# Six weight units of a transformer's first block by seven products of halves (Strassen's scheme, one level)

### What does this kernel compute?

```python
h = rmsnorm(x, pre_norm_g[l])                          # 256 x 1024
proj = jnp.einsum('bsd,de->bse', h, w_in[l])           # w_in 1024 x 6144
q, k, v, g_attn, x_lru, g_lru = jnp.split(proj, SPLIT_POINTS, axis=-1)
o = diff_attention(qh, kh, vh, lam)
...
xc = causal_depthwise_conv(x_lru, conv_w[l], conv_b[l])
hr = rg_lru(xc, ...)                                   # two gates from xc, then a scan
```

### What was edited?

The six units q0, q1, k0, k1, v0 and v1 are each split into halves of the contraction, of the columns and of the tokens, and computed as seven products of halves (Winograd's form of Strassen's scheme). VectorE makes four sums of the token halves once. GpSimd makes four sums of 128 x 1024 per unit out of the loaded weights. TensorE makes seven products of 4 x 2 (q, k) or 4 (v) matmuls, two of them on top of one that is kept in its bank. ScalarE copies seven partial results of 128 x 256 per unit, and VectorE joins them with five sums. The rest of the diff merges a few semaphores.

```diff
+SEVEN = ["q0", "q1", "k0", "k1", "v0", "v1"]
...
+        token_sums = [a.rearrange("p (k n) -> p k n", n=P) for a in
+                      (early[:, 0:HALF], early[:, HALF:D], diag[:, :], nq[:, 2 * D:2 * D + HALF])]
+
+        def weight_sums(n):
+
+            blocks = (spare[:, 0:D], spare[:, D:2 * D], spare[:, 2 * D:3 * D]) if n % 2 == 0 \
+                else (spare[:, 3 * D:4 * D], nq[:, 0:D], nq[:, D:2 * D])
+            return [b.rearrange("p (k n) -> p k n", k=4) for b in blocks]
+
+        def parts_of(n):
+
+            home = (sm, tail)[n % 2]
+            return [home[:, i * SEQ:(i + 1) * SEQ] for i in range(7)]
...
+            for n, name in enumerate(SEVEN):
+                w, (t1, t2, t4) = slot(UNIT_AT[name]), weight_sums(n)
+                top, bottom, left, right = slice(0, 4), slice(4, 8), slice(0, SEQ), slice(SEQ, 2 * SEQ)
+                pool.wait_ge(unit_ready[ring_slot(UNIT_AT[name])], 16 * LOAD_OF[UNIT_AT[name]])
+                if n >= 2:
+                    pool.wait_ge(s["unit_used"], UNIT_AT[SEVEN[n - 2]] + 1)
+                nc.gpsimd.tensor_tensor(t1, w[:, top, right], w[:, top, left], ALU.subtract)\
+                    .then_inc(s["weights_summed"], 1)
+                pool.wait_ge(s["weights_summed"], 4 * n + 1)
+                nc.gpsimd.tensor_tensor(w[:, top, right], w[:, bottom, right], w[:, top, right], ALU.subtract)\
+                    .then_inc(s["weights_summed"], 1)
+                nc.gpsimd.tensor_tensor(t2, w[:, bottom, right], t1, ALU.subtract).then_inc(s["weights_summed"], 1)
+                pool.wait_ge(s["weights_summed"], 4 * n + 3)
+                nc.gpsimd.tensor_tensor(t4, w[:, bottom, left], t2, ALU.subtract).then_inc(s["weights_summed"], 1)
...
+                if outs[0] == OUT_AT["ga0"]:
+                    pe.wait_ge(s["part_copied"], 7 * (len(SEVEN) - 1) + 5)
+                elif outs[0] >= 2:
...
+            def seven_products(name):
+
+                n = SEVEN.index(name)
+                w, (t1, t2, t4) = take_unit(name), weight_sums(n)
+                outs[0] += 1
+                banks = pp[:, :, :, 0:SEQ].rearrange("p a b n -> p (a b) n")
+                s1, s2, s3, s4 = token_sums
+                first, second = slice(0, P), slice(P, 2 * P)
+                top, bottom, left, right = slice(0, 4), slice(4, 8), slice(0, SEQ), slice(SEQ, 2 * SEQ)
+
+                def product(bank, tokens, weights, start=False):
+
+                    out = banks[:, bank, :]
+                    for k in range(4):
+                        if name in ("v0", "v1"):
+                            ins = nc.tensor.matmul(out, tokens[:, k, :], weights[:, k, :],
+                                                   start=start and k == 0, stop=(k == 3), skip_group_check=True)
+                            continue
+                        for c in range(2):
+                            ins = nc.tensor.matmul(out[:, c * P:(c + 1) * P], weights[:, k, c * P:(c + 1) * P],
+                                                   tokens[:, k, :], start=start and (k, c) == (0, 0), stop=(k == 3),
+                                                   skip_group_check=True)
+                    return ins
+
+                if n == 0:
+                    pe.wait_ge(s["proj_moved"], OUT_AT["xl0"] + 1)
+                else:
+                    pe.wait_ge(s["part_copied"], 7 * (n - 1) + 5)
+                product(0, h3[:, top, first], w[:, top, left], True).then_inc(s["product_made"], 1)
+                product(1, h3[:, bottom, first], w[:, bottom, left], True).then_inc(s["product_made"], 1)
+                pe.wait_ge(s["tokens_summed"], 4)
+                pe.wait_ge(s["weights_summed"], 4 * n + 2)
+                if n == 0:
+                    pe.wait_ge(s["proj_moved"], OUT_AT["xl1"] + 1)
+                else:
+                    pe.wait_ge(s["part_copied"], 7 * (n - 1) + 7)
+                product(2, s3, w[:, top, right], True).then_inc(s["product_made"], 1)
+                product(3, s1, t1, True).then_inc(s["product_made"], 1)
+                pe.wait_ge(s["weights_summed"], 4 * n + 3)
+                pe.wait_ge(s["part_copied"], 7 * n + 1)
+                product(0, s2, t2).then_inc(s["product_made"], 1)
+                pe.wait_ge(s["weights_summed"], 4 * n + 4)
+                pe.wait_ge(s["part_copied"], 7 * n + 3)
+                product(2, h3[:, bottom, second], t4).then_inc(s["product_made"], 1)
+                pe.wait_ge(s["part_copied"], 7 * n + 4)
+                return product(3, s4, w[:, bottom, right])
...
-            for name in ("xl0", "xl1", "q0", "q1"):
+            for name in ("xl0", "xl1"):
                 if name == "xl1":
                     pe.wait_ge(s["normed"], NT)
                 done(feature_major(name), name)
+            for name in ("q0", "q1"):
+                done(seven_products(name), name)
 
             w = take_unit("lru").rearrange("p k n -> p (k n)")
             pe.wait_ge(s["conv_done"], 1)
...
-            done(feature_major("k0"), "k0")
+            done(seven_products("k0"), "k0")
...
-            done(feature_major("k1"), "k1")
+            done(seven_products("k1"), "k1")
...
             for name in ("v0", "v1"):
-                done(token_major(name), name)
+                done(seven_products(name), name)
...
-                move(f"q{c}", qT[:, c * D:(c + 1) * D].rearrange("p (a n) -> p a n", a=2))
+            def part(name, i):
+
+                n = SEVEN.index(name)
+                if i == 0 and n >= 2:
+                    act.wait_ge(s["proj_moved"], OUT_AT[SEVEN[n - 2]] + 1)
+                if i < 6:
+                    act.wait_ge(s["product_made"], 6 * n + i + 1)
+                else:
+                    act.wait_ge(s["unit_used"], UNIT_AT[name] + 1)
+                bank = pp[:, :, :, 0:SEQ].rearrange("p a b n -> p (a b) n")[:, (0, 1, 2, 3, 0, 2, 3)[i], :]
+                nc.scalar.activation(parts_of(n)[i], bank, ACT.Copy).then_inc(s["part_copied"], 1)
+
+            for name in ("q0", "q1"):
+                for i in range(7):
+                    part(name, i)
...
+            part("k0", 0)
+            part("k0", 1)
             act.wait_ge(s["decay_log"], 1)
             nc.scalar.activation(lt[:, :], rg[:, :], ACT.Tanh).then_inc(s["tanh_made"], 1)
+            part("k0", 2)
+            part("k0", 3)
             step(nc.scalar.activation(xl[:, 0:KC * SEQ], rg[:, :], ACT.Exp, scale=-1.0))
-            move("k0", kT[:, 0:D].rearrange("p (a n) -> p a n", a=2))
+            for i in range(4, 7):
+                part("k0", i)
             act.wait_ge(s["unit_used"], UNIT_AT["lru"] + 1)
             for n in range(KC):
                 ins = nc.scalar.activation(ig3[:, n, :], pa8[:, n, :], ACT.Sigmoid, bias=col("b_i", n))
             ins.then_inc(s["igate_moved"], 1)
-            move("k1", kT[:, D:2 * D].rearrange("p (a n) -> p a n", a=2))
+            for i in range(7):
+                part("k1", i)
             act.wait_ge(s["mult_sq"], 1)
             nc.scalar.activation(lt[:, :], lt[:, :], ACT.Sqrt, scale=2.0).then_inc(s["mult_made"], 1)
-            for c in range(2):
-                move(f"v{c}", v3[:, :, c * HALF:(c + 1) * HALF])
+            for name in ("v0", "v1"):
+                for i in range(7):
+                    part(name, i)
...
+            step(V.tensor_tensor(s1, h3[:, 0:4, P:2 * P], h3[:, 4:8, P:2 * P], ALU.add), "tokens_summed")
+            V.tensor_tensor(s3, h3[:, 0:4, 0:P], h3[:, 0:4, P:2 * P], ALU.subtract).then_inc(s["tokens_summed"], 1)
+            counts["tokens_summed"] += 1
+            step(V.tensor_tensor(s2, s1, h3[:, 0:4, 0:P], ALU.subtract), "tokens_summed")
+            V.tensor_tensor(s4, h3[:, 4:8, 0:P], s2, ALU.subtract).then_inc(s["tokens_summed"], 1)
+
+            def parts_joined(name, to):
+
+
+                n = SEVEN.index(name)
+                blocks = to.rearrange("p (a b) (c n) -> p a b c n", a=2, c=2) if name[0] != "v" \
+                    else to.rearrange("p t (c n) -> p c t n", c=2)
+
+                def block(c, t):
+                    return blocks[:, c, t, :] if name[0] == "v" else blocks[:, c, :, t, :]
+
+                def shaped(a):
+                    return a if name[0] == "v" else a.rearrange("p (b n) -> p b n", b=2)
+
+                p1, p2, p7, p5, u2, u6, u5 = parts_of(n)
+                dve.wait_ge(s["part_copied"], 7 * n + 2)
+                V.tensor_tensor(block(0, 0), shaped(p1), shaped(p2), ALU.add)
+                dve.wait_ge(s["part_copied"], 7 * n + 4)
+                step(V.tensor_tensor(p7, p7, p5, ALU.add))
+                dve.wait_ge(s["part_copied"], 7 * n + 5)
+                V.tensor_tensor(block(1, 1), shaped(p7), shaped(u2), ALU.add)
+                dve.wait_ge(s["part_copied"], 7 * n + 6)
+                V.tensor_tensor(block(0, 1), shaped(u6), shaped(u2), ALU.add)
+                dve.wait_ge(s["part_copied"], 7 * n + 7)
```

(47 more changed lines are left out.)

### What does the profiler show before the change?

One profiled execution on the slowest core, in us unless ns is written; L12 is line 12 of the kernel. 1 busy time (PEld: TensorE's weight loads), 2 busy tenths in 40 slices (PEclk: granted clock), 3 DMA queues, 4 the chain that ended last, 5 costly groups with the idle time before them and its releaser, 6 DMA issues.

```text
span 1096.7 us, 10613 instructions
## 1 busy us (share of the span) xinstructions
PE 1012.4 (92%) x3533; PEld 561.7 (51%) x3533; DVE 646.4 (59%) x1497; ACT 451.2 (41%) x1165; POOL 311.6 (28%) x307
## 2 busy tenths in 40 slices
PE   9999999999999999999999888998898988777878
PEld 8886458544686465654454353554433433222224
DVE  4425355305443479786776676766558668667443
ACT  1143255311264137555554444355344454444333
POOL 3000000001000024544345354453434344443430
PEclk9999999999999999999999899999899999999999
DMA  9435432244625459999999999999999999999990
GB/s 347 151 114 224 153 124 106 77 154 172 230 87 230 173 215 420 420 413 415 421 422 420 422 421 421 421 420 422 422 420 422 421 422 416 421 421 422 421 412 32
DMA packets 46823, 347.26 MB, mean 317 GB/s; under 512 B 5072, under 2 KB 6480, under 8 KB 9264
## 3 DMA queue, kind: packets, MB, share of 16 engines
q0 software_dynamic: 37584, 269.89, 59.4%
q1 hardware_dynamic: 9184, 76.69, 18.5%
HBM read 345.25 MB, written 1.05 MB: 316 GB/s over the span
## 4 chain that ended last, share of the span: by engine, by line
PE 58%; DMA 29%; DVE 6%; ACT 5%; issue 2%; SPq 0%; POOL 0%; DVEq 0%
DMA xc_rg<-in_peer_uv,small 19%; PE pp L1131 16%; PE pp L650 8%; DMA tail<-in_peer_uv,small 6%; PE pp L686 5%; PE pp L682 4%; PE pp L668 3%; PE pp L811 3%; PE pp L831 3%; PE pp L789 3%; DMA spare<-in_peer_uv,small 2%; PE pp L1021 2%; PE pa L1086 2%; PE pp L1243 1%; DMA sm<-in_peer_uv,small 1%
## 5 line engine op out<-in xcount | busy, mean ns | idle before, releaser
L1588 ACT ACTIVATE small<-small 128x1 f32<-128x1 f32 x256 | 51.6, 201 | 312.3 <-DVE small L2301 311.0
L1602 ACT ACTIVATE diag<-ident,small 128x128 f32<-128x128 f32 x256 | 102.8, 402 | 8.4
L1131 PE MATMUL pp<-gl,diag 128*128 128x512 f32 x128 | 62.2, 608 | 19.8 <-ACT diag L1602 19.8
L1594 ACT ACTIVATE small<-small 128x1 f32<-128x1 f32 x256 | 75.4, 294 | 9.3
L1131 PE MATMUL pp<-sm,diag 128*128 128x512 f32 x128 | 64.5, 626 | 11.2 <-ACT diag L1602 11.2
L1131 PE MATMUL pp<-ig,diag 128*128 128x512 f32 x128 | 64.7, 630 | 9.7 <-ACT diag L1602 9.6
L1131 PE MATMUL pp<-tail,diag 128*128 128x512 f32 x128 | 62.3, 609 | 9.6 <-ACT diag L1602 9.6
L1131 PE MATMUL pp<-kT,diag 128*128 128x512 f32 x128 | 62.9, 614 | 8.9 <-ACT diag L1602 8.9
L604 POOL DMA_INDIRECT ig<-in_peer_uv,small x32 | 40.1, 1254 | 105.2 <-PE pa L1086 53.8
L650 PE MATMUL pp<-hT,ring 128*128 128x256 f32 x320 | 69.6, 379 | 0.0
L1131 PE MATMUL pp<-spare,diag 128*128 128x512 f32 x128 | 62.5, 611 | 6.9 <-ACT diag L1602 6.7
(11 more groups left out here) (493 smaller groups left out, 1919.5 us busy)
## 6 DMA issues: line engine op xcount, KB each, us to landing
ring<-in_wall SPq DMA_DIRECT2D x31, 2048.0 KB, 7.9
ring<-in_wall SPq DMA_DIRECT2D x3, 512.0 KB, 7.4
ring<-in_wall SPq DMA_DIRECT2D x1, 1280.0 KB, 9.7
xs<-in_x SPq DMA_DIRECT2D x2, 512.0 KB, 3.7
post_g<-in_rows POOLq DMA_DIRECT2D x2, 512.0 KB, 8.2
tail<-in_wall SPq DMA_DIRECT2D x1, 1024.0 KB, 10.9
kT<-in_wall SPq DMA_DIRECT2D x1, 1024.0 KB, 12.9
lt<-in_sub_keys SPq DMA_DIRECT2D x1, 1024.0 KB, 7.6
```

The lines of the kernel that those rows point to most:

```text
L1131: return nc.tensor.matmul(acc[t][:, c, :], diag[:, n * P:(n + 1) * P], rows_uv[page_of(g)][:, D + c * HALF:D + (c + 1) * HALF], start=Fals ...
L1588: nc.scalar.activation(acts[:, at:at + BATCH], dots[:, at:at + BATCH], ACT.Gelu_apprx_tanh)\
L1594: ins = nc.scalar.activation(wk[:, g % LAG:g % LAG + 1], acts[:, g % LAG:g % LAG + 1], ACT.Copy, scale=probs[:, g:g + 1])
L1602: nc.scalar.activation(diag[:, n * P:(n + 1) * P], ident[:, :], ACT.Copy, scale=wk[:, g % LAG:g % LAG + 1]).then_inc(s["diag_made"], 1)
```

### What were the times without the change?

| | |
|---|---|
| time, median of 3 | 1100.41 us (1098.94 to 1100.43) |
| profiled execution, span | 1096.7 us |
| TensorE matmul busy | 1012.4 us, 92% |
| VectorE busy | 646.4 us, 59% |
| ScalarE busy | 451.2 us, 41% |
| GpSimd busy | 311.6 us, 28% |
| share of the chain that ended last: TensorE, DMA, VectorE, ScalarE | 58%, 29%, 6%, 5% |
| mean granted TensorE clock | 0.987 of full |

### What was expected?

The prediction took TensorE to bound the kernel where the change acts: 82.7 us removed, 74.1 us added, 8.6 us less, with 0.6 us of the gain lost to waits. 1100.4 - 8.6 + 0.6 = 1092.4 us, range 1089.5 to 1099.5.

### Faster or slower?

New time over old: 1.0116, so slower.

| | before | after |
|---|---|---|
| median | 1099.93 us (4 runs) | 1111.99 us (1111.38 to 1112.68, 4 runs) |
| ratio to before | | 1.0116, 95% interval 1.0104 to 1.0129 |
| span of the profiled execution | 1096.7 us | 1109.5 us |
| TensorE matmul busy | 1012.4 us | 1004.8 us |
| VectorE busy | 646.4 us | 707.0 us |

What follows compares the result with a forecast made beforehand.

Steps and rivals of the forecast that it cites:

- The end is set by TensorE where the change acts: In the q, k and v projections, the chain that ended last runs on the tensor engine without a gap.
- TensorE saves 8.6 us: Six full projection units, 82.7 us, give way to products of halves taking 74.1 us, 8.6 us less on TensorE.
- GpSimd's sum costs twice VectorE's, 9.8 us a unit, under TensorE's 12 us: GpSimd's four 128x1024 weight sums per unit, at twice VectorE's 1.22 us each, keep up beside TensorE's products.
- The way to the slower side that the prediction named: GpSimd needs 4.5 us a sum, 108 us for six units; v1 ends near 134 us, kernel about 1109; slower: chance 0.11.
- VectorE's joins cost 2.5 us a unit and there are 2 us of margin: Joins behind the 12.95 us reciprocal delay ScalarE's copy of v0's first product; about 2 us margin, 0.6 us allowed for waits.
- Later work hangs on TensorE: Work after the projections follows TensorE's chain, so the gain there should reach the kernel's end.

### Why was the prediction wrong?

The prediction said 1092.4 us, range 1089.5 to 1099.5; the kernel took 1111.99 us, 1.0116 times the time before (1.0104 to 1.0129).

**The main cause.** A VectorE operation with two inputs in SBUF (the on-chip memory of both engines) that began while GpSimd was summing weight halves waited for the end of that sum, for some 2 us. The joins, the sums of partial results that VectorE now makes, took up to 2.57 us in place of 0.42 us. Three of them in q1 and five in k0, and the LRU steps behind them, delayed ScalarE's copies, so that TensorE stood still for 9.4 us in k0 and 6.7 us in v0 and then ran at half clock. Without the GpSimd sums the kernel took 1090.3 us, 0.9921 of before (0.9905 to 0.9938). Without the joins it took 1091.0 us (0.9927). With each GpSimd sum cut into four short instructions, and everything computed, it took 1092.6 us (0.9944). Either of the two kinds of sums alone leaves the gain in place; both together cost 1.2%.

- **"The end is set by TensorE where the change acts": true before, no longer after.** TensorE ran without a gap, but with little slack towards the other engines once the joins are in: with the GpSimd sums left out, the copies that it needs in k0 and v0 are done only some 1 us and some 3 us ahead.
- **TensorE saves 8.6 us: right.** A half-width matmul entry of 128 columns was priced at 0.111 us, from a burst of 16 in the attention's value products. It held over 112 in a row (12.51 us), and with the GpSimd sums left out the six units took 74.2 us in place of 82.7 us. There the whole gain came through: 1090.30 us beside 1098.71 us for the kernel before on the same chip, 8.4 us less.
- **GpSimd's sum costs twice VectorE's, 9.8 us a unit, under TensorE's 12 us: right.** It took 2.35 to 2.57 us, some 9.9 us a unit (only the last one, behind an LRU step, took 4.27 us), and with the joins taken out TensorE never waited for it. The way to the slower side that the prediction named, a sum of 4.5 us for which TensorE waits, didn't happen; the loss came by another way.
- **VectorE's joins cost 2.5 us a unit and there are 2 us of margin, "less if VectorE and GpSimd slow each other", 0.6 us taken off: this step failed.** The margin was about right, measured at some 3 us. The size of the wait was not: the joins of k0 took from 101.20 to 112.68 us, 11.5 us, where without the GpSimd sums they took 1.9 us. The LRU step behind them ended at 117.0 us and the copy of v0's first product at 119.3 us. The effect had a name in the prediction and was priced, with all such waits, at 0.6 us; in full TensorE lost 21.3 us.
- **The place where it struck first was not looked at.** GpSimd's early sums stretched the convolution's 24 operations from 10.0 to 34.8 us. So q0's joins began only at 66.6 us in place of 49.4 us, and q1's ran into the sums of k1 that started at 68.9 us; without the GpSimd sums q1's were done at 62.2 us. The prediction counted waits only for v0's first product and had no term for this stretch, where the larger gap arose.
- **The clock was left out.** It was 0.50 behind each gap, and the two gaps, 16.1 us, became a loss of 20.8 us. Against the 8.6 us saved, that and 0.5 us of waiting for the convolution make the 12.8 us by which the span grew, to 0.1 us.
- **Later work hangs on TensorE: right, in both directions.** v1 ended 12.8 us later and the span grew by 12.8 us; without the GpSimd sums v1 ended 8.4 us earlier and the span shrank by 8.1 us.

The trace of the kernel before has no row that gives the price, since GpSimd has no operation with two input tensors in it. The Trainium skill ("SBUF — State Buffer", section "Who interferes with whom") says that a VectorE instruction with two SBUF inputs contends with a GpSimd instruction that reads SBUF: the port pair that the two share is an exclusive lock, the one that issues first has it for the whole instruction, and the other fully blocks. The trace agrees: the join that started 0.06 us before a sum took 0.42 us, the next ones 2.46 to 2.57 us, and without the joins a sum that started 0.43 us after an LRU step took 4.09 us while the step kept its 2.29 us. The same section of the Trainium skill says that a VectorE instruction with at most one SBUF input, outside its two-port modes, does not contend with GpSimd. The reciprocal fits this, with 12.95 us beside the sums and without them; in which mode it ran no trace here shows.

### What carries over to other kernels?

Before moving elementwise work to an idle GpSimd, mark every VectorE operation with two SBUF inputs that will run beside it and add to each the length of one whole GpSimd instruction, not its share of the bytes; then ask who waits for the last of them. Where they must overlap, cut the GpSimd work into short instructions: the sums in quarters turned a loss of 1.2% into a gain of 0.56% (ratio 0.9944, 0.9928 to 0.9961). GpSimd pays for it: a sum in quarters took 2.79 us in place of 2.35 us, up to 5.25 us beside VectorE's work, and TensorE then waited for GpSimd's sums in v1, for 1.0 and 0.7 us. And test slack by adding the suspected work alone: the 24 sums put into the old kernel more than tripled the convolution's time and cost nothing, so an engine that looks harmless by itself can still be half of a loss.

### What did the runs show of the hardware?

- The wait is lopsided when the lengths are. A GpSimd sum of 2.35 us became 2.41 to 2.57 us beside joins of 0.42 us, which became 2.57 us. Behind a VectorE operation of 2.29 us it does wait: one took 4.27 us in the changed kernel, and with the joins left out others took 4.09 to 4.41 us.
- The wait hardly depends on the waiting operation's own length: 0.42 us became 2.57 us (+2.15), 2.29 us became 4.31 us (+2.02).
- Not only two inputs wait. A tensor_scalar of 128 x 2048 from SBUF to SBUF, which takes 1.23 us, took 2.88 us with the sums added to the old kernel. Beside the sums in quarters one of 128 x 8 took up to 0.66 us in place of 0.17 us. The reciprocal of 128 x 2048 stayed at 12.95 us.
- The granted clock was 0.50 (1.2 GHz of 2.4) behind gaps of 9.4 and 6.7 us on TensorE, and 1.00 in the stretches before them. The products behind the gaps took some 2.7 and 1.8 us longer for it.
